# The conv operand of a streaming encoder: one store to memory and four shifted loads in place of sixteen SBUF transfers

### What is the reference?

```python
def layer(x, conv_hist, w_in, ...):
    h = x @ w_in                                   # 1024 -> 6 blocks of 512
    u, v, ga, bv, bg, gb = split(h)
    y_a = gelu(u) * spatial_gating(layer_norm(gelu(v))) * silu(ga)
    a = bv * sigmoid(bg)
    full = concatenate([conv_hist, a], axis=1)     # 30 rows of history, then the new rows
    c = depthwise_conv(full, b_conv_w) + b_conv_b  # each of 512 channels by itself, 31 taps
    y_b = silu(layer_norm(c)) * silu(gb)
    x_new = layer_norm(ALPHA * x + concatenate([y_a, y_b]) @ w_out)
```

### What does the change do?

A tensor `arows` in memory (512 channels x 544 frames, bf16) is added. In each unit one transfer stores `a2T` into it (544 frames of a row, or 128 in the streams' unit); SyncE waits until it has landed; then one transfer for each shift (and each stream) loads 32 partitions of `Sb`, all 16 groups of channels, from `arows` at that shift. The number of completions that the conv and the history wait for is changed to fit; the conditions under which the shuffle begins are as before.

```diff
+    arows = dr("arows", [WA, 544], BF16, kind="Internal")
...
-        SB.append(SB[-1] + 16 * 16 * len(un.segs))
+        SB.append(SB[-1] + 16 * 4 * len(un.segs))
...
+        s_ar = sem("ar")
...
             e.wait_ge(s_ev["D"], pb.empty((n, "bv", 3)))
             if n:
                 e.wait_ge(s_grp, pb.full((n - 1, "conv", 3)))
+            wide = 128 if un.sample else 544
+            e.dma_start(out=arows.rearrange("(m p) t -> p m t", p=128)[:, :, 0:wide], in_=a2T[:, :, 0:wide]).then_inc(s_ar, 16)
+            e.wait_ge(s_ar, 16 * (n + 1))
             for s in range(4):
-                for q in range(4):
-                    for sg in range(len(segs)):
-                        e.dma_start(out=Sv[32 * s:32 * s + 32, :, sg, 0:ncol].rearrange("p (m f) c -> p m f c", f=4)[:, :, q, :],
-                                    in_=a2v[32 * q:32 * q + 32, :, sg, s:s + ncol]).then_inc(s_sb, 16)
+                for sg in range(len(segs)):
+                    c0 = 64 * sg + s
+                    e.dma_start(out=Sv[32 * s:32 * s + 32, :, sg, 0:ncol],
+                                in_=arows.rearrange("(g c) t -> c g t", c=32)[:, :, c0:c0 + ncol]).then_inc(s_sb, 16)
```

### What does the profiler show before the change?

How to read it: one execution, slowest core, us unless ns; L and a number is a source line. 1 busy time by engine, 2 the same in 40 slices (tenths; PEclk the granted TensorE clock), 3 DMA queues, 4 the chain that set the end, 5 groups by cost and what they waited for, 6 DMA issues and landing times.

```text
span 2421.0 us, 43188 instructions; the slowest of 8 cores (2386.4 to 2421.0 us)
## 1 busy us (share of the span) xinstructions
PE 2155.7 (89%) x14512; PEld 1003.9 (41%) x14512; DVE 1381.8 (57%) x2167; ACT 1092.7 (45%) x2007; POOL 862.9 (36%) x1269
## 2 busy tenths in 40 slices
PE   2599999999589999999858999999985999999995
PEld 1244444444234444444323444444433444444442
DVE  2256665666435566666553566666663566656665
ACT  0244445555234444555424544545442555544453
POOL 1044433443304443334232334343331234333344
PEclk8799999999689999999978999999997999999998
DMA  9554454444435545445896444443324334434430
GB/s 172 125 132 114 119 127 114 123 125 128 93 95 142 120 114 123 114 122 140 188 76 172 115 116 126 124 124 91 96 73 115 71 105 119 125 107 124 125 108 35
DMA packets 211976, 283.07 MB, mean 117 GB/s; under 512 B 98800, under 2 KB 164720, under 8 KB 207664
## 3 DMA queue, kind: packets, MB, share of 16 engines
q1 hardware_dynamic: 196528, 229.20, 35.9%
q0 software_dynamic: 15232, 51.12, 12.7%
HBM read 140.20 MB, written 85.54 MB: 93 GB/s over the span
## 4 chain that ended last, share of the span: by engine, by line
PE 70%; SPq 18%; DMA 6%; issue 3%; DVE 2%; ACT 0%; POOL 0%; DVEq 0%; POOLq 0%; ACTq 0%
PE pb L285 46%; SPq L815 16%; PE pb L312 10%; PE pb L297 9%; DMA Sb<-a2T 5%; PE pb L323 2%; SPq L803 2%; PE pb L357 1%; DVE a2T L569 1%; DMA xT<-xpT 1%; PE pb L373 1%; DVE yT L522 0%; POOL yT L732 0%; ACT vn L461 0%; ACT cT L402 0%
## 5 line engine op out<-in xcount | busy, mean ns | idle before, releaser
L373 PE MATMUL pb<-w_o,yT 128*128 128x512 bf16 x2080 | 461.1, 383 | 23.8 <-POOL yT L732 23.8
L413 ACT ACTIVATE nt_a<-xres 128x512 bf16<-128x512 f32 (+1 forms) x260 | 162.6, 625 | 602.2 <-DVE xres L542 602.0
L312 PE MATMUL pb<-Sb,Wst 128*32 128x512 bf16 (+1 forms) x4608 | 246.9, 374 | 186.1 <-DMA Sb<-a2T 171.6
L373 PEld LDWEIGHTS pb<-w_o,yT 128*128 128x128 bf16 x2080 | 205.0, 99 | 274.0 <-issue 33.6
L285 PE MATMUL pb<-xT,w_bg 128*128 128x512 bf16 (+1 forms) x1088 | 237.2, 378 | 23.9 <-DMA xT<-xpT 20.5
L312 PEld LDWEIGHTS pb<-Sb,Wst 128*32 128x32 bf16 x4608 | 129.0, 101 | 304.8 <-issue 219.1
L542 DVE SCALAR_TENSOR_TENSOR xres<-xres,pb 128x512 f32<-128x512 f32 (+1 forms) x260 | 173.0, 684 | 142.5 <-PE pb L373 142.4
L582 DVE SCALAR_TENSOR_TENSOR nt_a<-pb,nt_a 128x512 f32<-128x512 f32 (+1 forms) x34 | 22.6, 664 | 386.1 <-ACT nt_a L447 386.1
L728 POOL TENSOR_TENSOR tT<-tT,tmpa 128x512 f32<-128x512 f32 (+1 forms) x136 | 162.2, 1223 | 224.1 <-ACT tmpa L474 224.1
L719 POOL TENSOR_SCALAR sm<-mv 128x4 f32<-128x4 f32 (+1 forms) x34 | 7.9, 233 | 657.0 <-DVE mv L608 657.0
L528 DVE SCALAR_TENSOR_TENSOR xres<-xres,psc,pg 128x1024 f32<-128x1024 f32 x130 | 167.5, 1288 | 123.6 <-POOL prs L705 121.9
(11 more groups left out here) (86 smaller groups left out, 2835.2 us busy)
## 6 DMA issues: line engine op xcount, KB each, us to landing
Sb<-a2T SPq DMA_DIRECT2D x512, 135.0 KB, 3.3
xres<-xp SPq DMA_DIRECT2D x64, 512.0 KB, 7.3
x1f<-xres SPq DMA_DIRECT2D x64, 512.0 KB, 4.1
xres<-x1f SPq DMA_DIRECT2D x64, 512.0 KB, 5.7
yp<-xres SPq DMA_DIRECT2D x64, 512.0 KB, 3.0
xT<-xpT POOLq DMA_DIRECT2D x16, 1024.0 KB, 8.3
x1b<-xres POOLq DMA_DIRECT2D x64, 256.0 KB, 4.8
w_o<-wb POOLq DMA_DIRECT2D x4, 1024.0 KB, 36.9
```

The source lines that it names most:

```text
L312: ins = e.matmul(bank(key)[32 * g:32 * g + 32, c0:c0 + w], lhsT=Wst[:, 4 * m + g, mm, :], rhs=Sv[:, 4 * m + g, s, 4 * mm:4 * mm + w], star ...
L373: ins = e.matmul(bank(key)[:un.pt, :], lhsT=yT[:, k, 128 * j:128 * j + un.pt], rhs=W["o0" if n2 == 0 else "o1"][:, k, :], start=(k == 0), ...
L413: e.activation(out=junk[:PT, n2, :], in_=xres[j][:PT, 512 * n2:512 * n2 + 512], func=AF.Square, accum_out=pst[:PT, j, 1, n2:n2 + 1]).then_ ...
```

### How long did it take before?

| | |
|---|---|
| time before, median of 3 runs | 2425.71 us (2419.46 to 2428.13) |
| the profiled execution: its time, the span of its slowest core | 2422.72 us, 2421.0 us |
| spans of the 8 cores | 2386.4 to 2421.0 us |
| mean granted TensorE clock, slowest core | 0.951 |
| PE busy | 2155.7 us (89%) |
| DVE, ACT, POOL busy | 57%, 45%, 36% |
| chain that ended last, by engine | PE 70%, SPq 18%, DMA 6% |
| chain that ended last, lines of the shuffle | SPq L815 16%, DMA Sb<-a2T 5% |
| DMA | 283.07 MB, mean 117 GB/s |
| HBM read and written | 140.20 MB, 85.54 MB |

### What was expected?

TensorE was taken as the bound, with the conv waiting for its operand: a chain of 16.1 us in place of 14.3 us, 1.8 us more per unit, 61 us over 34 units, forecast 2488 us, range 2385 to 2580 us.

### Faster or slower?

The edit cost 6.5% of the run time.

| | before | after |
|---|---|---|
| time, median | 2423.8 us (4 runs) | 2584.18 us (4 runs) |
| ratio, 95% interval | | 1.0652 (1.0595 to 1.0708) |
| span of the slowest core, profiled | 2421.0 us | 2589.8 us |
| granted TensorE clock of that core | 0.951 | 0.928 |
| HBM read | 140.20 MB | 211.96 MB |

What follows compares the result with a forecast made beforehand.

Steps and rivals of the forecast that it cites:

- the conv waits for its operand, at the end of a chain from the last eviction: Before the conv, TensorE idles 186.1 us, 171.6 us of it for the sixteen transfers issued after the last eviction.
- 5.0 us in each of 34 units: TensorE's 171.6 us of idle time for the transfers before the conv, spread evenly over the units.
- the store with its landing takes 3.9 us: Start of the new chain, ahead of the loads: 0.6 us to issue the store, 3.3 us to land it.
- the loads would be faster than the sixteen transfers: Loads after the store: 2.2 MB at 230 GB/s in 9.6 us, against 188 GB/s at 81% busy before.
- the 2 us for the end: Last term of the new chain: about 2 us for the end of the last load.
- the wait would cost 61 us, with no firm price on the clock: TensorE idle before the conv grows 61 us over 34 units; lower granted clock only lengthens the upper side.
- 1.8 us more in a unit: New chain before the conv takes 16.1 us in place of 14.3 us, the difference all TensorE idle.
- large loads from memory might run at 287 GB/s, so that the kernel gains: Loads take 7.7 us, chain 13 us, gaining 1.3 us a unit, ending near 2380 us; faster given 0.2.

### Why the prediction had the direction and missed the size

**Main cause of the outcome.** The change put a store and its landing in series ahead of loads that are no faster than the sixteen transfers they replace. The sixteen transfers of a unit moved their 2048 rows in 12.1 us, the four loads in 12.3 us; the store with its landing and wait is 3.7 us on top (medians). The conv starts 18.3 us after the last eviction in place of 14.4 us (medians of 34 units). Over all units this wait grew by 131 us and the conv stages by 38 us, together 169 us, and the profiled span grew by 168.8 us. With the same loads and the same store, but the store issued behind loads of a second tensor, the kernel took 2411.88 us (before: 2422.13 us): without the series, no loss.

**That the conv waits for its operand, at the end of a chain from the last eviction: right.** The page put 171.6 of the 186.1 us of TensorE's idle time there down to the transfers; after, 300.9 of 305.5 us are put down to the loads. Only the reading "5.0 us in each of 34 units" was a mean that hid the usual unit: a few units waited for 7 to 50 us, and in the median of the units of 512 frames TensorE had idled 1.4 us before the conv.

**That the store with its landing takes 3.9 us: right.** It took 4.5 us in the unit shown and 3.7 us in the median.

**That the loads would be faster than the sixteen transfers: the step that failed.** The prediction read the DMA engines' busy share of 81% at 188 GB/s as room: full, they would move 230 GB/s, and the loads would need 9.6 us, 12.2 us with 0.6 us for the first issue and 2 us for the end. From the first load's issue to the last landing it took 14.1 us in the unit shown and 14.3 us in the median, as long as the sixteen transfers (14.0 us in the median). The data alone took 12.3 us in place of 9.6 us. No row stood behind the 2 us for the end; issue and end together took 1.9 us and not 2.6 us, so that term was no part of the loss. With the engines busy throughout, they moved 195 to 207 GB/s. A busy share of 81% is no measure of room, and the trace of the kernel before shows it in another unit, where hardly anything but its sixteen transfers filled the engines (us, busy PE, PEld, DVE, ACT, POOL; granted clock, DMA share, GB/s):

```profile
684.00:690.00 6.00, 0.00 (x0) 0.00 (x0) 3.84 (x4) 0.00 (x0) 1.51 (x4) 0.50 1.10 200
```

At a share of 1.10 they moved 200 GB/s, hardly more than the 188 GB/s at 0.81. The packets of the sixteen transfers took 82 ns in the median, those of the full queue 98 ns, so the longer queue only made each packet slower.

What was full was not the engines. Each load goes to 32 neighbouring partitions. With the 32 partitions of each load spread over all 128 (every fourth one) and all else kept, the packets took 48 ns and the kernel 2411.94 us; with 64 neighbouring partitions of one half 93 ns and 2577.79 us; without the shift 98 ns and 2584.34 us; with the rows read in another order 99 ns and 2590.18 us.

The Trainium skill (SBUF — State Buffer, Door 1: The DMA port swizzle) says that a transfer's bandwidth depends on how many of 16 ports its partitions reach, and that partitions 0 to 31 and 0 to 63 reach the same 8 of them; it states 189 and 196 GB/s for these, measured at 1 MiB. By that rule the trace agrees: 195 to 207 GB/s with 32 neighbours, hardly better with 64 in a half (93 against 98 ns a packet), and 363 to 371 GB/s with all 128. That ports are the mechanism is the page's word; the runs show which sets of partitions are slow.

**That the wait would cost 61 us, with no firm price on the clock: too small by 70 us, and the clock was worth a price.** I foresaw 1.8 us more in a unit. The wait grew by 131 us over 34 units, 3.9 us each; the 2.1 us by which the loads were foreseen too fast make up, over 34 units, some 70 us. And TensorE, idle for longer, lost its granted clock: in the unit shown it idled some 6 us in place of 1.6 us, the conv ran at a mean of 0.72, between 1.2 and 2.4 GHz, and took 9.75 us in place of 7.09 us at 1.00. With matmuls that nobody reads put into the gap the operand came as late as with the change, and the kernel took 2545.67 us in place of 2584.18 us, 38.5 us less. These two terms, 70 us and 38 us, add up to 108 us above the 61 us foreseen, and 61 and 108 us make the 169 us by which the span grew. The range left 92 us above the forecast, up to 2580 us: room for either of the two, but not for both.

**That large loads from memory might run at 287 GB/s, so that the kernel gains: this rival's condition did not hold here**, because of where the loads land and not because of memory. (Its own sum comes to 13.4 us, not 13 us, with the 2 us for the end in it, and so to some 2395 us.) With the loads on all 128 partitions the kernel took 2399.2 us against 2422.13 us, ratio 0.9904 (0.9877 to 0.9930), although the store still stood in series. That variant fills the operand with rows in the wrong places; it shows what the loads' rate is worth and is not a kernel to use.

**What stays open.** In the stretch at 200 GB/s above the sixteen transfers of before ran at the same limit as the loads; in the unit first read, at 188 GB/s and a share of 0.81, two of the issues took 1.55 and 1.24 us in place of 0.59 us, and the issue may have held them for a part. The bursts, 12.1 and 12.3 us, say that both limits lay close together. No run moved the sixteen transfers to other partitions, so it is not shown that their limit, too, is the 32 neighbours.

### What carries over to other kernels?

Taking away DMA issues pays only if the transfers behind them can go faster than the issues let them; look at the rate of the destination first, and at which partitions it covers, not only at how many. Extrapolate a rate from a busy share only after looking for a stretch where the same kind of transfer has the engines full; here one at a share of 1.10 showed 200 GB/s. A store and loads that depend on it cost the landing of the store in series, 3.7 us here in the median, so the loads have to win that back. And a wait that leaves TensorE idle for longer was paid twice here: 131 us in the wait and some 38 us in the slower matmuls behind it.

### What did the runs show of the hardware that was not expected?

- 32 partitions are not always slow and 64 are not always faster: packets of 1080 bytes took 98 ns to 32 neighbours, 93 ns to 64 neighbours in one half, 48 ns to 128, and 48 ns to 32 partitions four apart.
- Loads that start 0, 2, 4 and 6 bytes into the stored rows were as fast as loads that all start at the same place (98 ns both, 2584.18 and 2584.34 us). Both went to 32 neighbouring partitions, and that limit may hide a difference.
- The DMA share of a stretch can be over 1 (1.14 here) with the engines at little more than half of the rate that they reach in another run (195 to 207 against 363 to 371 GB/s): it tells that packets are in flight, not that the engines move what they can.
